# Down weights of the experts issued by ScalarE instead of SyncE

**Profiler page.** The page is one execution under the profiler, slowest core; times in us unless marked ns, Lnnn a source line. Parts: engine busy times, 40 slices in busy tenths (PEclk is TensorE's granted clock), DMA queues, the critical chain, the costliest instruction groups (busy, mean ns, idle before and its releaser), DMA issues.

```text
span 791.0 us, 12310 instructions
## 1 busy us (share of the span) xinstructions
PE 660.4 (83%) x4471; PEld 471.0 (60%) x4472; DVE 360.3 (46%) x631; ACT 201.7 (26%) x406; POOL 124.4 (16%) x207
## 2 busy tenths in 40 slices
PE   5999999999699989779998375977888899799740
PEld 5999988899698889744444323433444454445310
DVE  5658778698677585542115671111111122012138
ACT  6453655313223422240111100111111111112113
POOL 0100102015100100300000341212212312312110
PEclk9999999999799999989999556999898999899975
DMA  9333322230900000048000433799999999968935
GB/s 276 88 81 80 94 68 80 75 71 2 344 2 1 2 1 1 1 173 343 28 27 27 186 85 88 284 402 410 416 413 414 399 389 356 400 264 334 372 111 229
DMA packets 73225, 146.71 MB, mean 185 GB/s; under 512 B 14448, under 2 KB 50620, under 8 KB 64847
## 3 DMA queue, kind: packets, MB, share of 16 engines
q1 hardware_dynamic: 67343, 137.39, 47.1%
q0 software_dynamic: 5824, 8.54, 3.0%
HBM read 139.66 MB, written 16.60 MB: 198 GB/s over the span
## 4 chain that ended last, share of the span: by engine, by line
PE 65%; DMA 16%; DVE 12%; issue 3%; ACT 2%; SPq 1%; POOLq 0%; POOL 0%; DVEq 0%; ACTq 0%
PE ps L1748 19%; PE ps L2043 15%; DMA wd<-w_down 12%; PE ps L1838 8%; PE ps L1986 7%; PE ps L1969 2%; DMA xg<-h_rows,gcur 2%; DVE XX L1440 2%; PE ps L2007 1%; DVE x L1666 1%; PE ps L2068 1%; PE ps L1772 1%; PE ps L1761 1%; PE ps L1697 1%; DMA expert_rows<-yo,osid 1%
## 5 line engine op out<-in xcount | busy, mean ns | idle before, releaser
L2043 PE MATMUL ps<-gu,xT 128*64 128x256 f32 x1024 | 133.7, 407 | 27.1 <-DMA wd<-w_down 19.9
L2043 PEld LDWEIGHTS ps<-gu,xT 128*64 128x64 f32 x1024 | 73.4, 144 | 83.0 <-issue 34.5
L1748 PE MATMUL ps<-hhi,whi 128*128 128x256 f32 (+1 forms) x416 | 119.5, 287 | 3.1 <-DVE wlo L1152 1.6
L1748 PE MATMUL ps<-hlo,whi 128*128 128x256 f32 (+1 forms) x416 | 117.3, 282 | 0.0
L1748 PE MATMUL ps<-hhi,wlo 128*128 128x256 f32 (+1 forms) x416 | 117.2, 282 | 0.0
L1619 DVE SCALAR_TENSOR_TENSOR gact<-gth,ps 128x128 f32<-128x128 f32 x32 | 9.2, 288 | 163.6 <-ACT gth L947 163.6
L1748 PEld LDWEIGHTS ps<-hhi,whi 128*128 128x128 f32 x416 | 78.3, 188 | 9.1 <-issue 6.2
L1748 PEld LDWEIGHTS ps<-hhi,wlo 128*128 128x128 f32 x416 | 78.4, 189 | 0.0
L1748 PEld LDWEIGHTS ps<-hlo,whi 128*128 128x128 f32 x416 | 78.2, 188 | 0.0
L2043 PE MATMUL ps<-wd,aT 128*64 128x512 f32 x256 | 62.9, 613 | 0.4 <-ACT aT L951 0.4
L1986 PE MATMUL ps<-wout,yT 128*128 128x512 f32 x128 | 59.2, 621 | 0.0
(11 more groups left out here) (362 smaller groups left out, 978.9 us busy)
## 6 DMA issues: line engine op xcount, KB each, us to landing
gu<-w_gate SPq DMA_DIRECT2D x32, 1024.0 KB, 9.4
gu<-w_up SPq DMA_DIRECT2D x32, 1024.0 KB, 11.5
wd<-w_down SPq DMA_DIRECT2D x32, 1024.0 KB, 14.6
wraw<-w_in SPq DMA_DIRECT2D x26, 512.0 KB, 3.8
wout<-w_out SPq DMA_DIRECT2D x1, 4096.0 KB, 16.3
yk<-expert_rows SPq DMA_DIRECT2D x8, 512.0 KB, 6.5
x<-x_prompt SPq DMA_DIRECT2D x4, 512.0 KB, 7.8
s<-state_delta SPq DMA_DIRECT2D x4, 512.0 KB, 6.2
```

Source lines behind the costliest of these rows:

```text
L1748: last = mm(ps[:, 2 * (n % 2) + half, 0:hi - lo], weights[:, c, :], h[:, c, lo:hi], start=c == 0 and j == 0, stop=c == KT - 1 and j == len ...
L2043: last = mm(ps[g * CAP:(g + 1) * CAP, bank, 0:width], left(c), right(c, g), start=c == 0, stop=c == steps - 1)
```

**Old kernel.**

- median of the runs: 791.69 us
- profiled execution, its own time: 792.93 us
- its span on the core: 791.0 us
- TensorE busy (share of the span): 660.4 us (83%)
- ScalarE busy: 201.7 us (26%)
- DMA queue of SyncE: 137.39 MB, 47.1% of 16 engines' span
- chain that ended last: TensorE 65%, DMA 16%, VectorE 12%

**Task.**

```python
gate = jnp.einsum('btd,edf->btef', h, w_gate)     # 32 x 1024 x 256
up = jnp.einsum('btd,edf->btef', h, w_up)         # 32 x 1024 x 256
act = jax.nn.silu(gate) * up * combine[..., None] # combine: top 2 of 8 in the best of 4 groups
return jnp.einsum('btef,efd->btd', act, w_down)   # 32 x 256 x 1024
```

**Change tried.** The loads of down weights for rounds 1 to 7 are issued by ScalarE, on its own DMA queue, between `act_T` of the next expert and the `tanh_gate` behind it, and with the same wait for `expert_done` and the same semaphore of the slot. Gate and up weights are still issued by SyncE, and so are all three loads of the first four experts.

```diff
+        def load_down(eng, e, u):
+            eng.dma_start(wd[u][:, :, :], w_down[bass.ds(e, 1)].rearrange("o p c d -> (o p) c d")).then_inc(weights_in[u], 16)
...
-            def load_expert(e, u):
+            def load_up(e, u):
                 for n in range(2):
                     sp.dma_start(gu[u][:, n], w_gu[n][bass.ds(e, 1)].rearrange("o p c f -> (o p) c f")).then_inc(weights_in[u], 16)
-                sp.dma_start(wd[u][:, :, :], w_down[bass.ds(e, 1)].rearrange("o p c d -> (o p) c d")).then_inc(weights_in[u], 16)
+
+            def load_expert(e, u):
+                load_up(e, u)
+                load_down(sp, e, u)
...
             with sp.Fori(1, ROUNDS) as it:
                 for u in range(ROUND):
                     sp.wait_ge(expert_done, ROUND * (it - 1) + u + 1)
-                    load_expert(ROUND * it + u, u)
+                    load_up(ROUND * it + u, u)
...
                     act_T(e, u % 2)
+                    if u and not last:
+                        next_down(it + 1, u - 1)
+                    elif u == 0 and not first:
+                        next_down(it, ROUND - 1)
                     if not (last and u == ROUND - 1):
                         tanh_gate(e + 1, (u + 1) % 2)
...
+            def next_down(it, u):
+
+                act.wait_ge(expert_done, ROUND * (it - 1) + u + 1)
+                load_down(act, ROUND * it + u, u)
```

More of the change, by code:

```diff
@@ L472, in rest_of_tokens @@
             eng.tensor_tensor(hlo[:, :, tokens(i)], hT[:, :, tokens(i)], hhi[:, :, tokens(i)], ALU.subtract).then_inc(h_lo, 1)
+        w_down = A["w_down"].rearrange("o e (c p) d -> (o e) p c d", c=2)
+        def load_down(eng, e, u):
+            eng.dma_start(wd[u][:, :, :], w_down[bass.ds(e, 1)].rearrange("o p c d -> (o p) c d")).then_inc(weights_in[u], 16)
         @block.sync
@@ L537, in _ @@
             w_gu = [A[n].rearrange("o e (p c) f -> (o e) p c f", c=KT) for n in ("w_gate", "w_up")]
-            w_down = A["w_down"].rearrange("o e (c p) d -> (o e) p c d", c=2)
-            def load_expert(e, u):
+            def load_up(e, u):
                 for n in range(2):
                     sp.dma_start(gu[u][:, n], w_gu[n][bass.ds(e, 1)].rearrange("o p c f -> (o p) c f")).then_inc(weights_in[u], 16)
-                sp.dma_start(wd[u][:, :, :], w_down[bass.ds(e, 1)].rearrange("o p c d -> (o p) c d")).then_inc(weights_in[u], 16)
+            def load_expert(e, u):
+                load_up(e, u)
+                load_down(sp, e, u)
             for z in range(2):
```

**Forecast.** The prediction took the kernel to be bound by its transfers where the change acts, with DMA engines busy at 414 GB/s. Nothing removed on the path and 0 to 3 us added gave 792.5 us, range 786 to 800.

**Effect.** About level: a run takes 0.35% more time than it did.

The changed kernel took 796.77 us (median of 20 runs, 792.19 to 799.74), the kernel before 794.08 us (20 runs, 789.32 to 796.87). The ratio is 1.0035 with a 95% interval of 1.0018 to 1.0052: about 2.8 us slower (0.0035 x 794), a small but clear loss. The profiled execution took 797.22 us, its span is 795.3 us, and TensorE's mean granted clock is 0.915, against 0.913 in the profile before.

What follows compares the result with a forecast made beforehand.

Steps and rivals of the forecast that it cites:

- within 1%: Whole kernel: the outcome of a time within 1% of the kernel before, given a chance of 0.76.
- 0 to 3 us: Time added where a later expert's down weights take half the rate from nearer gate weights (1.05 MB, 2.5 us).
- the path would gain nothing: On the path the change removes nothing: no byte is removed or added, 28 issues move from SyncE to ScalarE.
- the steady stretch would hold its rate: From 560 to 600 us the DMA engines are busy throughout at 414 GB/s and don't run dry.
- the late issue is harmless: Down weights are still issued some 15 us ahead of need, with 2.1 MB per expert queued meanwhile.
- ScalarE has room for the issue: The issue falls in ScalarE's 1.61 us gap; one took 0.38 us on SyncE, so the tanh isn't delayed.
- the last weights would land near 752 us: At the last expert: both queues share the engines, the sum of bytes stays, so the last landing stays near 752.
- The way to a slower end that was named: Third queue delays each gather 1 to 2 us, late issues idle engines 28 times a third of a microsecond: 803 us.

**Why the prediction was right, and where its reasons were not.**

**The outcome.** The prediction was 792.5 us with a range of 786 to 800 us and "within 1%" as the likeliest case. Measured were 796.77 us and a ratio of 1.0035, inside both. The sum was to add 0 to 3 us to the time before; about 2.8 us were added. That this lies inside is luck: the 3 us were worked out from a delay of weights, and it was a delay of gathered rows that was measured. Of the 4.3 us between 792.5 and 796.77, 2.4 us come from the time before, which was 791.69 us as the median of three runs and is 794.08 us as that of 20.

**The main cause.** The loss comes from the second weight queue, and from one spot. Near 681 us of the kernel before, TensorE stands idle for rows that GpSimd gathers, and GpSimd issues that gather late because it first waits for a scatter. With the down loads on ScalarE's queue two weight queues compete with GpSimd's queue there instead of one: the scatter took 7.72 us in place of 7.08, the gather 10.13 in place of 8.43, and TensorE's idle time grew from 5.18 to 7.52 us, 2.34 us of the measured 2.8. With only the down loads of experts 23, 24 and 25, those in flight at that spot, issued by ScalarE, the kernel took 797.34 us (ratio 1.0033); with the other 25 issued by ScalarE and these three by SyncE it took 794.83 us (1.0004). TensorE's clock is not the cause: behind the wait it was at 0.50 of full speed for 5.54 us before and at 0.52 for 5.20 us after, and from the landing of the gathered rows to the end both kernels took 110 us (109.98 and 109.85). The remaining half microsecond isn't resolved.

**That the path would gain nothing and the steady stretch would hold its rate: right.** From 560 to 600 us the engines moved 415 GB/s after and 414 before. The Trainium skill, "DMA: Bandwidth & Descriptors", section "Issuing engines are not separate DMA queues", says that starting transfers from several engines saves only the time to issue them; on the rate the trace agrees, with 418 GB/s before and after in the stretch of the gather as well.

**That the late issue is harmless: right.** With one queue, and the down loads issued as late as in the change, the kernel took 794.79 us (1.0007).

**That ScalarE has room for the issue: right.** The tanh follows the copy after the same 1.61 us of idle time. The issue, 0.39 us long, starts 0.11 us before the copy ends (564.60 and 564.71 us) and is over well ahead of the tanh.

**Where the 0 to 3 us would come from: the step that failed.** The prediction held the gather of 8.43 us at 672.59 for something that the change doesn't touch, and put the added time on weights: down weights of a later expert that take half of the rate from a nearer expert's gate weights. But the gather is itself a transfer on the shared engines, and it was this transfer that was stretched, to 10.13 us, with the scatter ahead of it. The delay of weights exists too, but hides behind the gather: with the gather issued one expert earlier, TensorE waits 2.53 us for expert 24's weights instead, and the change still costs about 0.4% (791.02 us with it, 788.02 us without).

**That the last weights would land near 752 us: wrong.** The sum of bytes doesn't set that time. The last down load landed at 755.81 us: everything behind the gather was some 4 us late in the profiled execution (about 2 us of it were there ahead of the scatter and aren't put on the change), and the engines had been 72% busy from 680 to 720 us. The prediction also read the 18.23 us of the last down load before the change as a wait. They are the time from its issue to its landing; TensorE stood idle for 0.40 us:

```profile
751.86 1.95 PE L2043 MATMUL ps<-gu,xT 128*64 128x256 f32 x16 [0.40 <-DMA wd<-w_down]
```

**The way to a slower end that was named: right in kind, wrong in its price.** It was a third queue that makes each gather wait 1 to 2 us longer, plus idle engines from the late issues, for 803 us. The median gather did go from 8.3 to 9.6 us. But of the 15 gathers in the expert stage only one was waited for, so the price is paid once and not per gather, and the late issues cost nothing that could be measured.

**What to carry to other kernels.**

A queue more doesn't make full DMA engines faster; it divides them anew, and the transfers that were alone against one queue get less. Before large loads move to another queue, look along the chain of waits for small transfers of a further queue (here a gather and the scatter ahead of it) and ask which loads are in flight beside them: three of 28 made the whole loss. A transfer that "the change doesn't touch" is touched when it shares the engines; better to issue it earlier, which without the change was worth about 1% here (788.02 us): 5.18 us of waiting, and some 2.9 us of work at the lower clock behind it.

**What the runs showed of the hardware that was not expected.**

The two weight queues were served packet for packet, 339 and 336 packets in the 10.13 us of the gather, though one had 2.46 MB and the other 1.31 MB to show for it. The gather's queue lost 58 to 46 GB/s (0.49 MB in 8.43 us, 0.47 MB in 10.13 us), less than a fall from one half to one third would be, while the total stayed at 418 GB/s. The first packets of this gather came some 2 us after its issue, before (674.66 us) and after (677.41 us); once they flow, the three queues get equal counts, as from 678 to 686 us after the change (queue, packets, MB, share of 16 engines):

```profile
q1 hardware_dynamic: 259, 1.86, 55.5%
q10 hardware_dynamic: 257, 0.99, 30.3%
q0 software_dynamic: 252, 0.48, 16.1%
```

With one weight queue GpSimd's queue had less than half: 318 packets against 518 from 674 to 682 us before.
